# Experts' rows fetched one expert at a time, copies and row sums shared between ScalarE and VectorE in a mixture-of-experts stage

## The diff under test

Each expert's rows are now prepared and fetched by themselves, one expert ahead: expert 0 before the loop, and expert e+1 during every expert e but the last. The one-hots for the next list are made at unit 8 (before: at unit 5 of odd experts, six of them), the gated one-hots at unit 18 (before: 6). Ahead of the loop VectorE copies the second half of the turned rows out, where ScalarE copied both, and the overflow flag and the later rounds' positions are made after expert 0's one-hots. At the end ScalarE takes the sums and the sums of squares of the first two token tiles of `resid`, and VectorE the statistics of the third.

```diff
-            ("xtok", [P, 2, D]), ("oh", [P, NT, 2 * CAP]), ("ohT", [P, NT, P], F32R),
+            ("xtok", [P, D]), ("oh", [P, NT, CAP]), ("ohT", [P, NT, P], F32R),
...
                         if u == 12 and ahead:
-                            pe.wait_ge(oh_ready, (i + 1) // 2 + 1)
+                            pe.wait_ge(oh_ready, i + 2)
                             pe.wait_ge(sc_added, 3 * i + 1)
-                            indices(pe, ps[4][:, 0:2], 2)
+                            indices(pe, ps[4][:, 0:1])
...
-                        if ahead and 2 <= j < 6:
+                        if ahead and 2 <= j < 4:
                             if j == 2:
-                                pe.wait_ge(rows_in, 16 * (i + 3))
-                            turn_rows(pe, (j - 2) // 2, j % 2)
+                                pe.wait_ge(rows_in, 16 * (i + 2))
+                            turn_rows(pe, j - 2)
...
-                    if on and i % 2 and 32 <= u < 36:
-                        gathered_high(act, i + 1 + (u - 32) // 2, (u - 32) // 2, u % 2)
+                    if on and u in (32, 33):
+                        gathered_high(act, i + 1, (i + 1) % 2, u - 32)
...
-                    for p in range(NE // 2):
-                        pool.wait_ge(index_ready, p + 1)
-                        if p:
-                            pool.wait_ge(ga_done, 4 * p)
-                        for e in range(2):
-                            fetch(e)
+                    for e in range(NE):
+                        pool.wait_ge(index_ready, e + 1)
+                        if e:
+                            pool.wait_ge(ga_done, 2 * e)
+                        fetch()
...
                     pe.wait_ge(oh_ready, 1)
-                    indices(pe, ps[6][:, 64:66], 2)
+                    pe.wait_ge(rows_out, NT)
+                    indices(pe, ps[4][:, 0:1])
                     idle_products(5)
-                    pe.wait_ge(rows_in, 32)
-                    for e in range(2):
-                        for h in range(2):
-                            turn_rows(pe, e, h)
+                    pe.wait_ge(rows_in, 16)
+                    for h in range(2):
+                        turn_rows(pe, h)
                     for e in range(NE):
                         on = e < NE - 1
-                        up_units(pe, e, 3 if e else 0, on and e % 2)
-                        down_units(pe, e, on and e % 2)
+                        up_units(pe, e, 3 if e else 0, on)
+                        down_units(pe, e, on)
...
-                    for c in range(2):
-                        w = slice(512 * c, 512 * c + 512)
-                        for i, (t0, n) in enumerate(TILES):
-                            act.wait_ge(tk_turned, NT * c + i + 1)
-                            nc.scalar.activation(htok[0:n, i, w], ps[2 * i + c][0:n, :], ACT.Copy).then_inc(rows_out, 1)
+                    for i, (t0, n) in enumerate(TILES):
+                        act.wait_ge(tk_turned, i + 1)
+                        nc.scalar.activation(htok[0:n, i, 0:512], ps[2 * i][0:n, :], ACT.Copy).then_inc(rows_out, 1)
...
                     nc.scalar.activation(wsm[:, 0, 0:1], eps[:, 0:1], ACT.Sqrt)
+                    for t in range(2):
+                        act.wait_ge(sc_added, 1 + NT * (NE - 1) + t + 1)
+                        nc.scalar.activation(gEh[:, 8 * t:8 * t + 8, :].rearrange("p k t -> p (k t)"), resid[:, t, :], ACT.Copy,
+                                             accum_out=rsum[:, t:t + 1])
+                        nc.scalar.activation(gEl[:, 8 * t:8 * t + 8, :].rearrange("p k t -> p (k t)"), resid[:, t, :], ACT.Square,
+                                             accum_out=rsq[:, t:t + 1]).then_inc(row_sums, 1)
...
+                    for i, (t0, n) in enumerate(TILES):
+                        dve.wait_ge(tk_turned, NT + i + 1)
+                        V.tensor_copy(htok[0:n, i, 512:D], ps[2 * i + 1][0:n, :]).then_inc(emptied, 1)
                     dve.wait_ge(slots_done, 1)
 
-                    c.link(V.tensor_reduce(cmx[:, 0:1], ps[6][:, 32:32 + NE], AX.X, ALU.max))
-                    c.link(V.tensor_scalar(cmx[:, 1:2], cmx[:, 0:1], float(CAP), None, ALU.is_gt))
-                    V.tensor_copy(iu[:, 0:1], cmx[:, 1:2]).then_inc(flag_ready, 1)
...
+                    onehot(0)
+                    c.link(V.tensor_reduce(cmx[:, 0:1], ps[6][:, 32:32 + NE], AX.X, ALU.max))
+                    c.link(V.tensor_scalar(cmx[:, 1:2], cmx[:, 0:1], float(CAP), None, ALU.is_gt))
+                    V.tensor_copy(iu[:, 0:1], cmx[:, 1:2]).then_inc(flag_ready, 1)
...
-                    onehot(0, 1)
-                    index_out(dve, 1, ps[6][:, 64:66], 2)
-                    dve.wait_ge(rt_exp, 1)
+                    index_out(dve, 0)
+                    dve.wait_ge(row_sums, 1)
...
-                            if u == 5 and e % 2 and e < NE - 1:
-                                dve.wait_ge(slots_done, (e + 1) // 2 + 1)
-                                onehot(e + 1, e + 2)
-                            if u == 6:
+                            if u == 8 and e < NE - 1:
+                                dve.wait_ge(slots_done, e + 2)
+                                onehot(e + 1)
+                            if u == 18:
                                 onehot_gated(e, e)
...
                     for t in range(NT):
                         scatter_add(dve, NE - 1, t)
-                        dve.wait_ge(sc_added, 1 + NT * (NE - 1) + t + 1)
-                        tile_stats(s, t)
+                    dve.wait_ge(sc_added, 1 + NT * NE)
+                    tile_stats(s, 2)
                     s.sync()
-                    for t in range(NT):
-                        tile_moments(s, t)
+                    tile_moments(s, 2)
+                    dve.wait_ge(row_sums, 3)
+                    s.link(V.tensor_scalar(mv[:, 0:2, 0], rsum, 1.0 / D, None, ALU.mult))
+                    s.link(V.tensor_tensor(rsm, mv[:, 0:2, 0], mv[:, 0:2, 0], ALU.mult))
+                    s(V.scalar_tensor_tensor(out=mv[:, 0:2, 1], in0=rsq, scalar=1.0 / D, in1=rsm, op0=ALU.mult, op1=ALU.subtract))
                     s.sync()
```

More of the change, by code:

```diff
@@ L2370, in program @@
                                                                        sem("slots_done"), sem("flag_ready"), sem("index_ready"))
-        rt_exp, rt_top, rt_read = sem("rt_exp"), sem("rt_top"), sem("rt_read")
+        row_sums, rt_top, emptied = sem("row_sums"), sem("rt_top"), sem("emptied")
         tk_turned, rows_out = sem("tk_turned"), sem("rows_out")
@@ L2396, in program @@
         tokid = ea(NT)
+        rsum, rsq, rsm = ea(2), ea(2), ea(2)
         tokint = ea(NT).bitcast(I32)
-        index = ea(2).bitcast(I32)
+        index = ea(1).bitcast(I32)
         ha = Area(hT[:].rearrange("p k t -> p (k t)"))
@@ L2413, in up_unit @@
                     e = i % 2 if isinstance(i, int) else 0
[L2414 to L2418, removed]
+                    if u < 2:
+                        pe.wait_ge(xg_ready, 2 * i + u + 1)
                     w = halves(moe0 + u, (4, 512))
@@ L2449, in down_units @@
                         if j == 0 and ahead:
-                            pe.wait_ge(index_ready, (i + 1) // 2 + 1)
+                            pe.wait_ge(index_ready, i + 2)
                         pe.wait_ge(e_ready, EGRP * i + (2 * j + 1) // 4 + 1)
@@ L2503, in turn_hidden, with indices, turn_rows @@
                     ins.then_inc(e_turned, 1)
-                def indices(pe, out, experts):
-                    for e in range(experts):
-                        for t in range(NT):
-                            ins = rel.mm(out[:, e:e + 1], oh[:, t, CAP * e:CAP * e + CAP], tokid[:, t:t + 1],
-                                         start=(t == 0), stop=(t == NT - 1))
+                def indices(pe, out):
+                    for t in range(NT):
+                        ins = rel.mm(out, oh[:, t, :], tokid[:, t:t + 1], start=(t == 0), stop=(t == NT - 1))
                     ins.then_inc(slots_done, 1)
-                def turn_rows(pe, e, h):
+                def turn_rows(pe, h):
                     for k in range(4):
-                        ins = rel.mm(ps[2 * e + h][:, P * k:P * k + P], xtok[:, e, 512 * h + P * k:512 * h + P * k + P], ident[:],
+                        ins = rel.mm(ps[h][:, P * k:P * k + P], xtok[:, 512 * h + P * k:512 * h + P * k + P], ident[:],
                                      is_transpose=True, start=True, stop=True)
@@ L2543, in hidden_out, with rows_view @@
                                              scale=gslot[0:CAP]).then_inc(yh_ready, 1)
-                def rows_view(e, h):
-                    return ps[2 * e + h][:, :].rearrange("p (k t) -> p k t", k=4)
+                def rows_view(h):
+                    return ps[h][:, :].rearrange("p (k t) -> p k t", k=4)
                 def gathered_high(act, i, e, h):
                     act.wait_ge(ga_done, 2 * i + h + 1)
```

(93 more changed lines are left out.)

## The computation

```python
D_MODEL = 1024; SEQ = 256; DEC_SEQ = 32; N_EXPERTS = 8; TOP_K = 2; D_FF_EXPERT = 3584

def swiglu(h, w1, w3, w2):
    return (jax.nn.silu(h @ w1) * (h @ w3)) @ w2

def moe_ffn(h, router, w1, w3, w2):
    logits = (h @ router).astype(jnp.float32)
    top_val, top_idx = lax.top_k(logits, TOP_K)
    top_w = jax.nn.softmax(top_val, axis=-1)
    gate = jnp.sum(jax.nn.one_hot(top_idx, N_EXPERTS) * top_w[..., None], axis=-2)
    out = gate[..., 0:1] * swiglu(h, w1[0], w3[0], w2[0])
    for e in range(1, N_EXPERTS):
        out = out + gate[..., e:e + 1] * swiglu(h, w1[e], w3[e], w2[e])
    return out

# in trunk(), per layer:
#   f = swiglu(...) on even layers, moe_ffn(...) on odd layers
#   h = layer_norm(DEEPNORM_ALPHA * h + f, ln2_g[l], ln2_b[l])
```

## Where the time went without the edit

| what | value |
|---|---|
| time, median of three | 1897.86 us (1896.08 to 1899.85) |
| profiled execution: its time / its span | 1897.39 / 1895.7 us |
| TensorE busy in the span | 1834.0 us (97%) |
| VectorE / ScalarE / GpSimd busy | 1438.3 / 1118.2 / 95.5 us |
| chain that ended last: TensorE / VectorE | 46% / 7% of the span |
| granted TensorE clock, mean | 0.988 |
| memory traffic, mean over the span | 243 GB/s |

### Profiler output for the unedited kernel

How to read it: one execution, slowest core, us unless ns; L and a number is a source line. 1 busy time by engine, 2 the same in 40 slices (tenths; PEclk the granted TensorE clock), 3 DMA queues, 4 the chain that set the end, 5 groups by cost and what they waited for, 6 DMA issues and landing times.

```text
span 1895.7 us, 27693 instructions
## 1 busy us (share of the span) xinstructions
PE 1834.0 (97%) x11355; PEld 1566.6 (83%) x11355; DVE 1438.3 (76%) x1618; ACT 1118.2 (59%) x1239; POOL 95.5 (5%) x152
## 2 busy tenths in 40 slices
PE   6999999999999999999999999999999999999995
PEld 5779898999977799897887888888888888888884
DVE  3986277644348872675989889988899898998997
ACT  2465344444233664445777777767777677677773
POOL 5101000000030010001000000000000000000000
PEclk9999999999999999997999999999999999999998
DMA  6233274455421331744999999999999999999992
GB/s 175 74 112 97 68 213 154 156 158 177 141 77 49 115 118 47 192 154 154 368 374 339 380 357 347 369 346 367 365 349 371 350 360 377 341 372 370 338 376 108
DMA packets 262272, 462.40 MB, mean 244 GB/s; under 512 B 32400, under 2 KB 111456, under 8 KB 262140
## 3 DMA queue, kind: packets, MB, share of 16 engines
q1 hardware_dynamic: 259598, 455.92, 69.2%
q0 software_dynamic: 1152, 4.19, 0.6%
q10 hardware_dynamic: 1390, 0.44, 0.1%
HBM read 456.30 MB, written 4.22 MB: 243 GB/s over the span
## 4 chain that ended last, share of the span: by engine, by line
PE 46%; DVE 7%; issue 0%; ACT 0%; DMA 0%; DVEq 0%; POOL 0%; ACTq 0%; POOLq 0%
PE ps L360 46%; DVE wl L391 4%; DVE resid L2629 2%; DMA xtok<-hrow,experts 0%; DVE oh L2575 0%; DVE stats L599 0%; ACT wh L385 0%; DVE hT L2601 0%; DVE resid L2914 0%; DVE resid L2919 0%; DVE experts L2581 0%; DVE resid L744 0%; DVE resid L750 0%; DVEq L2407 0%; POOL xtok L2565 0%
## 5 line engine op out<-in xcount | busy, mean ns | idle before, releaser
L391 DVE TENSOR_TENSOR wl<-ring,wh 128x2048 fp32r<-128x2048 f32 x385 | 880.4, 2289 | 195.8 <-ACT wh L385 192.1
L385 ACT ACTIVATE wh<-ring 128x2048 fp32r<-128x2048 f32 x385 | 739.6, 1923 | 298.7 <-PE ps L360 298.6
L360 PE MATMUL ps<-wh,xgh 128*128 128x512 f32 x896 | 354.7, 396 | 2.6 <-DVE wl L391 2.4
L360 PE MATMUL ps<-wh,xgl 128*128 128x512 f32 x896 | 349.3, 390 | 0.0
L360 PE MATMUL ps<-wl,xgh 128*128 128x512 f32 x896 | 349.1, 390 | 0.0
L360 PE MATMUL ps<-hPh,ringr 128*128 128x288 f32 x1024 | 228.5, 304 | 2.4 <-DVE ringr L442 2.3
L360 PEld LDWEIGHTS ps<-wh,xgh 128*128 128x128 f32 x896 | 168.3, 188 | 40.6 <-DVE wl L391 5.8
L360 PEld LDWEIGHTS ps<-wh,xgl 128*128 128x128 f32 x896 | 168.2, 188 | 35.8
L360 PEld LDWEIGHTS ps<-wl,xgh 128*128 128x128 f32 x896 | 168.4, 188 | 32.9
L360 PEld LDWEIGHTS ps<-hPh,ringr 128*128 128x128 f32 x1024 | 170.6, 189 | 9.1 <-issue 5.0
L360 PE MATMUL ps<-hPl,ringr 128*128 128x288 f32 x512 | 151.9, 297 | 0.0
(11 more groups left out here) (418 smaller groups left out, 2584.1 us busy)
## 6 DMA issues: line engine op xcount, KB each, us to landing
ring<-in_moe_w SPq DMA_DIRECT2D x336, 1024.0 KB, 5.9
ring<-in_w_in SPq DMA_DIRECT2D x38, 1024.0 KB, 5.2
ring<-in_ffn_w SPq DMA_DIRECT2D x33, 1024.0 KB, 5.3
ring<-in_w_out SPq DMA_DIRECT2D x8, 1024.0 KB, 9.6
ring<-in_w_in SPq DMA_DIRECT2D x32, 128.0 KB, 3.0
ring<-in_w_oa SPq DMA_DIRECT2D x16, 256.0 KB, 6.1
ring<-in_w_ob SPq DMA_DIRECT2D x8, 512.0 KB, 7.2
resid<-in_x_prompt SPq DMA_DIRECT2D x1, 1024.0 KB, 5.1
```

What stands on the lines that cost most here:

```text
L360: ins = nc.tensor.matmul(*a, **k)
L385: nc.scalar.activation(wh[:, k % WS, :], ring[:, s:s + SLOT], ACT.Copy).then_inc(hi_ready, 1)
L391: ins = nc.vector.tensor_tensor(wl[:, k % WS, :], ring[:, s:s + SLOT], wh[:, k % WS, :].bitcast(F32), ALU.subtract)
```

## Expected

The prediction took TensorE to bound the expert loop, so that only its work moved in or out and the stretches around the loop count. It summed 3.0 − 2.0 + 0.6 + 2.0 = 3.6 us, giving 1894.2 us, range 1890.5 to 1897.5.

## Timing with the edit

The edit hardly moved the run time (-0.45%).

| | before | after |
|---|---|---|
| time, median | 1896.08 us (5 runs, 1895.0 to 1899.85) | 1888.20 us (5 runs, 1887.61 to 1891.68) |
| profiled execution: its time / its span | 1897.39 / 1895.7 us | 1888.20 / 1886.5 us |
| TensorE busy | 1834.0 us (97%) | 1830.3 us (97%) |
| VectorE / ScalarE / GpSimd busy | 1438.3 / 1118.2 / 95.5 us | 1438.0 / 1121.4 / 91.4 us |
| granted TensorE clock, mean | 0.988 | 0.991 |

The ratio of the times is 0.9955, 95% interval 0.9944 to 0.9965: about 8.5 us less (6.6 to 10.6).

A forecast was written before the change was run, and what follows sets the result against it.

The forecast's parts named there:

- TensorE bounds the expert loop: Expert loop: TensorE busy 125.28 of 126 us in an odd expert, 121.67 of 122 in an even one, at full clock.
- Ahead of the loop, a gain of 3.0 us: Before the loop: fewer list products, one-hots and small operations, some 2.7 us together; the loop's start gains about 3.0 us.
- Fewer one-hots and small operations ahead of the list products: Before the loop: three of six one-hots, about 0.5 us, and the flag and later positions, about 0.8, leave the path.
- six list products fewer: Before the loop: six of twelve list products leave the path, half of 2.72 us, 1.36 us gained.
- The time from the last list product to the first turn: Before the loop: five idple products still take 7.47 us; the turns started only 0.26 us after them; 0.3 us was forecast.
- 2.0 us given back in expert 0, which now prepares expert 1: Expert 0: six list products and eight turns move in, one share of an odd expert's 4.0 us extra, 2.0 us lost.
- 0.6 us from less idle time in the loop: Expert loop: TensorE idles 0.72 us in an odd expert, 0.33 in an even one; fewer one-hots gain 0.6 us in total.
- 2.0 us from the row sums on ScalarE: At the end: two of three pairs of statistics, 1.29 us each, leave VectorE's chain; a gain of 2.0 us.

## Looking back

### Why the prediction was wrong: an idle time behind a branch that it did not read

The change made the kernel 7.9 us faster by the medians, where 3.6 us were forecast. The largest part is the fetch of one expert's rows at a time, 3.4 us net; what the forecast left out altogether is 2.2 us of idle time behind a branch at the end.

**TensorE bounds the expert loop.** Right: after the change it is busy 123.43 of 123.74 us in an expert. Moving the one-hots of the changed kernel back to the old units (5 and 6, not 8 and 18) left experts 1 to 6 at 742.59 us against 742.56.

**Ahead of the loop, a gain of 3.0 us.** Right in kind and somewhat small: from the end of the slot counts to the first product it went from 15.16 to 11.53 us, 3.6 us less. Fewer one-hots and small operations ahead of the list products gave 1.4 us (1.3 forecast), six list products fewer 1.3 (1.36 forecast). The time from the last list product to the first turn fell by 0.85 us, from 7.60 to 6.75, where 0.3 was forecast on the ground that the five idle products (matmuls whose results nobody uses) would stay at 7.47 us. They took 6.90 in the changed kernel. But before the change they weren't what the turns waited for. The chain of waits there ran past them, through the first fetch's issue on GpSimd (POOL) and then the second fetch's own time, from its issue to its landing:

```profile
877.58 1.18 POOL xtok L2565
878.76 0.30 issue
879.07 5.00 DMA xtok<-hrow,experts
```

With seven memsets added to the old kernel the idle products took 6.08 us instead of 7.47, TensorE waited 1.77 us for the rows, and the whole stretch was no shorter (15.28 us). With a single fetch there is no first issue of 1.18 us to wait for, and the two ways are nearly equal: the stretch took 11.53 and 11.67 us where the idle products ended last (6.90 and 7.14 us), and 11.01 and 10.97 us in two kernels with the same order in which the fetch did. How long the idle products take goes with TensorE's clock: 7.47 us at a granted clock of 0.60, 6.90 at 0.65, 5.97 at 0.76. With the fetch alone put in and the old order kept, they took 6.44 us by the timeline and the stretch 11.78 us.

**2.0 us given back in expert 0, which now prepares expert 1.** Right in kind: 125.79 to 127.44 us, 1.65. The forecast halved the 4.0 us by which an odd expert (which prepared two) was longer than an even one; but 0.4 us of those were TensorE waiting for VectorE, as its busy time differed by only 3.6 us. Half of that is 1.8.

**0.6 us from less idle time in the loop.** Too small: experts 1 to 6 went from 744.07 to 742.56 us, 1.5 us. The reason is one list per expert and not the later units, since with the fetch alone put into the old kernel, one-hots at units 5 and 6, it was 742.33, and with the one-hots of the changed kernel moved back to these units 742.59. Before, in an odd expert, six one-hots stood in a row while VectorE was still catching up after the additions, and the chain of waits stayed on VectorE for 25 us:

```profile
1025.11 2.20 DVE wl L391
1027.31 1.18 DVE oh L2575 x6
1028.49 2.20 DVE wl L391
1030.70 0.77 DVE experts L2581 x3
...
1037.12 100.89 PE ps L360 x473
```

After the change it leaves VectorE 10 us into the expert:

```profile
1016.39 2.21 DVE wl L391
...
1018.65 113.39 PE ps L360 x523
```

TensorE's idle time per pair fell from 1.05 to 0.61 us, which is 1.3 of the 1.5 us over three pairs. That the six one-hots in a row are the cause is read from this chain; no run moved them alone.

**2.0 us from the row sums on ScalarE.** Right: 8.08 to 6.29 us, 1.8 us, and the same 1.8 with the sums alone in the old kernel (6.29) or taken out of the changed one (8.08). ScalarE's copy and square came to 1.05 us each with the reading of the sum, close to the 0.98 that was taken.

**The step that failed** is that the sum stopped at the statistics and took the rest of the end as fixed. Behind the branch over the later rounds of experts, which these inputs don't need, VectorE stood idle for 2.76 us before and 0.53 us after: 2.2 us, the largest missing term, and the chain of the kernel before already showed its 2.76 us. Without the clock's share, which is told below, the traces give 7.45 us against the forecast's 3.6; of the 3.85 us between them this is 2.2, the loop 0.9, the stretch ahead of it 0.6 and expert 0 0.35, less 0.2 for the row sums. The idle time is neither the row sums' doing nor that of the single fetch as such, but of where the code lies. Counted over VectorE's records in the traces, the branch was number 1855 before and 1859 after. The row sums alone in the old kernel put it at 1852: 2.76 us. The single fetch alone put it at 1859, and the changed kernel without the row sums has it at 1862: 0.53 us in both. Seven idle memsets put into the old kernel moved it to 1862: 0.53 us. Six one-hots left out of the changed kernel moved it to 1853: 2.85 us, and that kernel was 4.45 us faster than the old one where the changed one was 7.9 us faster. In all three kernels with the long idle time a packet of instructions moves 1.0 us after the branch, inside it; in the five with the short one none does. So VectorE most likely waits there for the code at the branch's target; that it depends on the code's place is shown, that the packet is this code is inferred from its time. The Trainium skill, page "Runtime: NRT & Kernel Launch", section "Instruction fetch mechanics", says that code is fetched ahead in sequence, in blocks of 16 KiB (256 instructions), and that a taken branch whose target isn't in the two blocks at hand waits for a fetch. The traces agree in that seven instructions more, or six fewer, switch the wait on or off by themselves; the packet inside it carries 8 KB, half of such a block (39 packets of its queue move 0.32 MB in each trace). Which boundary is crossed isn't shown; in these kernels the limit lies between numbers 1855 and 1859.

**What the forecast could not hold: 1.4 us of TensorE's clock.** In the router products and the turning of the tokens the two traces differ by 1.4 us, and the code in them doesn't. The granted clock in windows of 2 us, before:

```profile
865.00:867.00 2.00, 2.00 (x12) 0.50 0.00 0
867.00:869.00 2.00, 2.00 (x12) 0.59 0.54 203
```

and after:

```profile
865.00:867.00 2.00, 2.00 (x14) 0.63 0.20 75
867.00:869.00 2.00, 2.00 (x22) 1.00 0.64 228
```

The clock is at half (1.2 GHz) in both and comes back to full (2.4 GHz) sooner in the second; TensorE is busy all through these windows. The Trainium skill, page "TensorE: Matmul & The Clock Gate", section "Part 1: The HAM clock gate", names the same two levels, and these windows agree with it. The stretch took 12.15 us in the old kernel, 10.75 in the changed one, 10.69 with the row sums alone and 10.70 with the fetch alone, 12.16 with all but the row sums, 12.07 with the one-hots back at units 5 and 6, 12.15 with the seven memsets and 11.99 with the six one-hots fewer: short and long with and without each part of the change. So in these eight traces it goes with no part of the change, and is chance in the comparison of the two. Without it and the 0.35 us that the trace is ahead before the first router product, the traces give 9.2 − 1.75 = 7.45 us, which the interval of the ratio holds (6.6 to 10.6 us).

So the main cause of the gain is the single fetch, about 3.4 us net. Alone in the old kernel, with the short idle time that its place in the code brings, it made it 5.5 us faster by the medians (ratio 0.9973). It gives 3.4 us ahead of the loop and 1.7 in the loop, and costs 1.7 in expert 0 (15.16 to 11.78, 744.07 to 742.33 and 125.79 to 127.49 us with it alone); the row sums add 1.8, and the place of the code 2.2. The new order ahead of the loop, with the copies shared out, adds 0.25 in this pair of traces (11.78 to 11.53). It brings the list products 0.8 us closer to the slot counts (2.12 to 1.30), and in the other traces that have it the stretch took 10.97 to 11.67 us.

### What to carry to other kernels

Follow the chain of waits to the last instruction before adding up a change at the end: an "issue" piece of 2 us or more behind a branch depended on the place of the code here, and six or seven instructions earlier on that engine switched it on or off. Spread small work where a second engine is catching up: with six one-hots in every other expert TensorE stood idle for 1.05 us in two experts, with three in each 0.61. When the difference of two stretches is used as the price of the work in them, compare their busy times, since part of the difference may be waiting.

### What the hardware showed that was not expected

The idle time behind a taken branch was 2.76 to 2.85 us in three kernels and 0.53 us in five, with no value between; seven instructions more or six fewer were enough to switch it. A stretch of equal code ahead of the loop took 10.7 to 12.2 us, as TensorE's clock stayed at half for a longer or shorter time; where it was back for the idle products, in the changed kernel with the one-hots at units 5 and 6, they took 5.97 us (granted clock 0.76), and the fetched rows arrived after them:

```profile
874.97 5.97 PE L665 MATMUL ps<-ident 128*128 128x512 f32 x10
881.59 1.09 PE L360 MATMUL ps<-ident,xtok 128*128 128x128 f32 x8 [0.65 <-DMA xtok<-hrow,experts]
```

So the two ways into the loop, the idle products and the fetch, are within about 1 us of each other in the changed kernel; an estimate from these traces is that shortening only one would show little.
